# RMS norms whose scale is applied after the projection, earlier weights, and a shifted order of attention steps

### Which function is being tuned?

```python
def rms_norm(x, g):
    return x * rsqrt(mean(x * x, axis=-1) + EPS) * g

def first_block(x, ...):
    for l in range(DEPTH):                      # DEPTH = 2
        h = rms_norm(x, attn_norm_g[l])
        proj = h @ w_in[l]                      # 1024 -> 3584
        rq, rk, rv, rg, dq, dk, dv = split(proj)
        ret = rms_norm(retention_bidir(rq, rk * 64 ** -0.5, rv), ret_norm_g[l]) * silu(rg)
        dqn = rms_norm(dq, dq_norm_g[l]) * 64 ** -0.5     # per head of 64
        dkn = rms_norm(dk, dk_norm_g[l])
        da = rms_norm(diff_attention(dqn, dkn, dv, lam, slopes), diff_norm_g[l]) * (1 - lam_init)
        x = x + concatenate([ret, da]) @ w_out[l]
        h = rms_norm(x, ffn_norm_g[l])
        x = x + (silu(h @ w_gate[l]) * (h @ w_up[l])) @ w_down[l]    # hidden 2816
    return x
```

### Which lines change?

In block 1 the norm's inverse root is no longer applied to x ahead of the matmuls. The tiles that the units read are x times the gain alone, split by ScalarE and VectorE; the packing of the squares and the spreading of the inverse root are put between matmuls of the first two units; the spread result is copied to a tile `rb`, and every accumulator of the projection and of the gate and up units is multiplied by `rb` as VectorE takes it from PSUM. VectorE takes over what ScalarE copied out; in the gated MLP it multiplies the gate before and after the SiLU, which ScalarE now does in place. A SiLU is called ahead of the loop (and the loop's first turn is written out), so that the table is loaded there. At the start x, gains and weights are asked for in another order. In block 2 the loads of the first two pairs of q's weights are issued ahead of the rotary tables, one tail of head sums moves later, and the step that multiplies by the values moves from three steps back (after the transposes) to four steps back (ahead of them), in both attentions.

```diff
-POOL_TILES = {"norm": (2, 4, 6), "mix": (0, 2, 5, 3, 6), "fin2": (0, 2, 4, 6)}
+POOL_TILES = {"late": (), "norm": (2, 4, 6), "mix": (0, 2, 5, 3, 6), "fin2": (0, 2, 4, 6)}
...
-        add("norm", block=block, layer=layer, which=which, T=T)
+        add("late" if block == 1 else "norm", block=block, layer=layer, which=which, T=T)
...
+            sp.dma_start(small[:, 0:GAINS], d["small"][:, 0:GAINS]).then_inc(gains_in, 16)
...
+                        elif par:
+                            sp.wait_ge(x_in[1], 16)
...
+                        else:
+                            sp.wait_ge(x_in[3], 16)
...
                 if roped(ph):
-                    sp.wait_ge(n_xn_ready, KT * ph["norm0"])
+                    weights(dict(ph, pairs=(0, 2)))
+                    sp.wait_ge(n_xn_ready, KT * (ph["norm0"] - 2 * DEPTH))
                     sp.dma_start(s_cos[:], d["rope"][0]).then_inc(tab["rope"], 16)
                     sp.dma_start(s_sin[:], d["rope"][1]).then_inc(tab["rope"], 16)
                     sp.dma_start(s_band[:], d["band"]).then_inc(tab["swa"], 16)
                 if "weight" in ph:
-                    weights(ph)
+                    weights(dict(ph, pairs=(2, 4)) if roped(ph) else ph)
...
-                for par, k in LATE_LAST if hidden else alternate(6 if ph["T"] == S else 3):
+                order = LATE_LAST if hidden else alternate(KT if late else 6 if ph["T"] == S else 3)
+                for step, (par, k) in enumerate(order):
...
+                    if late and step == (9 if first else 3):
+                        pack_norm(ph["fresh"])
+                    if late and step == (13 if first else 10):
+                        spread_norm(ph["fresh"])
...
                     unit(ph, 0, 0, first, ends[0])
-                    unit(ph, 0, 1, first)
+                    unit(ph, 0, 1, first, ends[0])
...
-                    if k == 5:
+                    if k == (KT + 2 if ph["T"] == T2 and n == 2 else 5):
...
-            def norm(ph):
+            def pack_norm(ph):
 
                 n0, T = ph["norm0"], ph["T"]
-
                 if n0 == 0:
-                    for k in range(KT):
-                        pe.wait_ge(n_sq_ready, k + 1)
-                        for mm in pack_chunks(n_sq[k % 2], T, k == 0, k == KT - 1):
-                            mm.then_inc(n_sum, 1)
-                else:
-                    pe.wait_ge(n_added, (KT - 1) * n0)
-                    pack_chunks(n_sum_sq, T, True, False)
-                    pe.wait_ge(n_sq_ready, KT * n0 + KT - 1)
-                    pack_chunks(n_sq[0], T, False, False)
-                    pe.wait_ge(n_sq_ready, KT * n0 + KT)
-                    for mm in pack_chunks(n_sq[1], T, False, True):
-                        mm.then_inc(n_sum, 1)
-                pe.wait_ge(n_recip, n0 + 1)
-                spread_chunks(T)
+                    pe.wait_ge(mats_in, 16)
+                pe.wait_ge(n_added, (KT - 1) * (n0 + 1))
+                pack_chunks(n_sum_sq, T, True, False)
+                pe.wait_ge(n_sq_ready, KT * n0 + KT - 1)
+                pack_chunks(n_sq[0], T, False, False)
+                pe.wait_ge(n_sq_ready, KT * n0 + KT)
+                for mm in pack_chunks(n_sq[1], T, False, True):
+                    mm.then_inc(n_sum, 1)
+
+            def spread_norm(ph):
+                pe.wait_ge(n_recip, ph["norm0"] + 1)
+                spread_chunks(ph["T"])
...
-                for s in range(48 + 3):
+                for s in range(48 + 4):
                     j, b = divmod(s, 6)
                     if 2 <= s < 48:
                         score(s)
                     if j == 0 and b < 3:
                         turn_v(0, b)
+                    if s >= 4:
+                        values(s - 4)
                     if 2 <= s < 50:
                         turn(s - 2)
-                    if s >= 3:
-                        values(s - 3)
...
-                for s in range(32 + 3):
+                for s in range(32 + 4):
                     if 0 < s < 32:
                         score_swa(s)
                     if s == 1:
                         pe.wait_ge(acc_free, ph["unit0"])
                         turn_swa_v(1)
+                    if s >= 4:
+                        values(s - 4)
                     if 2 <= s < 34:
                         turn(s - 2)
-                    if s >= 3:
-                        values(s - 3)
...
+            def hi_late(ph, k):
+
+                gain = col("g_" + ph["which"], KT * ph["layer"] + k)
+                act.activation(h_hi[:, k, 0:S], xT[:, k, 0:S], ACT.Copy, scale=gain).then_inc(h_hi_ready, 1)
+
+            def root(ph):
+                act.wait_ge(n_sum, ph["chunk0"] + len(chunks(ph["T"])))
+                act.activation(n_rs[:], n_packed, ACT.Sqrt, bias=eps1[:]).then_inc(n_std, 1)
+
+            def late_end(ph, split):
+
+                n0 = ph["norm0"]
+                hi_late(ph, 0)
+                act.wait_ge(acc_free, ph["unit0"])
+                act.wait_ge(n_added, (KT - 1) * (n0 + 1))
+                act.activation(n_sq[1][:, 0:S], xT[:, KT - 1, 0:S], ACT.Square).then_inc(n_sq_ready, 1)
+                hi_late(ph, 1)
+                hi_late(ph, 2)
+                split(1)
+                for k in range(3, KT):
+                    hi_late(ph, k)
+                root(ph)
+
+            def beginning(ph):
+
+                act.wait_ge(gains_in, 16)
+                for q in range(4):
+                    act.wait_ge(x_in[q], 16)
+                    hi_late(ph, 2 * q)
+                    hi_late(ph, 2 * q + 1)
+                    if q in (0, 2):
+                        hi_part(q // 2, 16, KT)
+                act.dma_start(lam_vec[:], d["lam"]).then_inc(loaded, 16)
+                act.dma_start(silu_c[:], d["c"]).then_inc(loaded, 16)
+                act.activation(stats[:, 20:21], eps1[:], ACT.Sqrt).then_inc(table_in, 1)
+                for k in range(KT):
+                    if k >= 2:
+                        act.wait_ge(n_added, k)
+                    act.activation(n_sq[k % 2][:, 0:S], xT[:, k, 0:S], ACT.Square).then_inc(n_sq_ready, 1)
+                root(ph)
...
+                        if late and isinstance(i, int) and i * 2 + par == KT - 1:
+                            late_end(phases[phases.index(ph) + 1], split)
+                            continue
...
+                    if ph["func"] == "silu" and i == 0:
+                        act.activation(stats[:, 23:24], eps1[:], ACT.Silu)
...
+                        if ph["weight"] == "w_in":
+                            split(par)
+                            if ph["func"] == "silu":
+                                gate = dst[:, bass.ds(i * 2 + (ph["tile0"] + par), 1), 0:S]
+                                act.wait_ge(acc_free, i * 2 + (ph["unit0"] + par + 1))
+                                act.activation(gate, gate, ACT.Silu)
+                            continue
...
-                    act.activation(glu_g[:], acc[0][:, 0:S], ACT.Silu).then_inc(acc_free, 1)
+                    act.wait_ge(acc_free, f * 2 + (ph["unit0"] + 1))
+                    act.activation(glu_g[:], glu_g[:], ACT.Silu).then_inc(glu_silu, 1)
...
-                units_of(ph, body)
+                units_of(ph, body, peel=1)
...
+            def late(ph):
+
+                n0 = ph["norm0"]
+                if n0 == 0:
+                    dve.wait_ge(gains_in, 16)
+                    dve.memset(n_sum_sq[:, 0:S], 0.0).then_inc(n_added, 1)
+
+                def lo(k):
+                    dve.wait_ge(h_hi_ready, KT * ph["h0"] + k + 1)
+                    dve.scalar_tensor_tensor(out=h_lo[:, k, 0:S], in0=xT[:, k, 0:S],
+                                             scalar=col("g_" + ph["which"], KT * ph["layer"] + k),
+                                             in1=h_hi[:, k, 0:S].bitcast(F32), op0=ALU.mult, op1=ALU.subtract
+                                             ).then_inc(h_dve, 1)
+
+                def invert():
+                    dve.wait_ge(n_std, n0 + 1)
+                    dve.reciprocal(n_rs[:], n_rs[:]).then_inc(n_recip, 1)
+
+                for k in range(KT):
+                    lo(k)
+                    if k == 5 and n0:
+                        invert()
+                if n0 == 0:
+                    for k in range(KT - 2):
+                        dve.wait_ge(n_sq_ready, k + 1)
+                        dve.wait_ge(n_added, k + 1)
+                        dve.tensor_tensor(n_sum_sq[:, 0:S], n_sum_sq[:, 0:S], n_sq[k % 2][:, 0:S], ALU.add
+                                          ).then_inc(n_added, 1)
+                    invert()
+                dve.wait_ge(n_cast, ph["chunk0"] + len(chunks(S)))
+                dve.tensor_copy(halves(row(rb[:])), spread_out(S)).then_inc(n_rb, 1)
+
+            def inverted(ph):
+
+                dve.wait_ge(n_rb, ph["norm0"])
+
+            def take_proj(ph):
+
+                inverted(ph)
+
+                def take(i, par):
```

(76 more changed lines are left out.)

14 lines of the change are left out of this document (5 added, 9 removed).

### What does the profiler show before the change?

How to read it: one execution, slowest core, us unless ns; L and a number is a source line. 1 busy time by engine, 2 the same in 40 slices (tenths; PEclk the granted TensorE clock), 3 DMA queues, 4 the chain that set the end, 5 groups by cost and what they waited for, 6 DMA issues and landing times.

```text
span 3067.4 us, 46468 instructions
## 1 busy us (share of the span) xinstructions
PE 2981.4 (97%) x16904; PEld 2398.4 (78%) x16904; DVE 1585.0 (52%) x2527; ACT 1144.6 (37%) x1735; POOL 1053.2 (34%) x458
## 2 busy tenths in 40 slices
PE   8999999999999999999999999999999899999999
PEld 6866788887857788877886687888888777878887
DVE  5357654556357544554315746541553348566372
ACT  4264441223274442232226733321332227543232
POOL 3433444443433444442220023332223240244443
PEclk9999999999999999999999999999999899999999
DMA  4421343433411344431111111121111110122222
GB/s 165 142 102 38 127 151 124 147 132 104 164 60 56 125 146 131 146 124 49 48 65 42 53 42 55 62 69 56 67 64 66 56 62 8 38 86 95 91 97 101
DMA packets 78029, 272.75 MB, mean 89 GB/s; under 512 B 8160, under 2 KB 15328, under 8 KB 77792
## 3 DMA queue, kind: packets, MB, share of 16 engines
q1 hardware_dynamic: 76256, 267.09, 26.2%
q10 hardware_dynamic: 1664, 4.18, 0.4%
HBM read 269.14 MB, written 2.10 MB: 88 GB/s over the span
## 4 chain that ended last, share of the span: by engine, by line
PE 58%; issue 26%; POOL 8%; DVE 5%; ACT 2%; POOLq 0%; DMA 0%; ACTq 0%; DVEq 0%
PE ps L663 43%; POOL w_lo L556 7%; PE ps L701 4%; PE ps L1085 1%; PE ps L772 1%; PE ps L1067 1%; PE ps L814 1%; DVE s_s L2081 1%; PE ps L928 1%; PE ps L917 1%; DVE s_s L2071 1%; PE ps L952 1%; PE ps L909 1%; DVE h_lo L1701 1%; PE ps L827 1%
## 5 line engine op out<-in xcount | busy, mean ns | idle before, releaser
L556 POOL TENSOR_TENSOR w_lo<-w_raw,w_hi 128x1024 fp32r<-128x1024 f32 (+1 forms) x364 | 945.0, 2596 | 1533.6 <-ACT w_hi L1178 1533.6
L663 PE MATMUL ps<-h_hi,w_hi 128*128 128x512 f32 (+1 forms) x2816 | 953.2, 372 | 8.2 <-POOL w_lo L556 4.2
L663 PE MATMUL ps<-h_hi,w_lo 128*128 128x512 f32 (+1 forms) x2816 | 945.1, 369 | 0.0
L663 PE MATMUL ps<-h_lo,w_hi 128*128 128x512 f32 (+1 forms) x2816 | 944.1, 368 | 0.0
L1178 ACT ACTIVATE w_hi<-w_raw 128x1024 fp32r<-128x1024 f32 (+1 forms) x364 | 406.4, 1116 | 1352.0 <-PE ps L663 1229.4
L663 PEld LDWEIGHTS ps<-h_hi,w_hi 128*128 128x128 f32 x2816 | 489.4, 188 | 116.2 <-issue 12.9
L663 PEld LDWEIGHTS ps<-h_hi,w_lo 128*128 128x128 f32 x2816 | 489.1, 188 | 90.8
L663 PEld LDWEIGHTS ps<-h_lo,w_hi 128*128 128x128 f32 x2816 | 488.4, 188 | 89.4 <-issue 0.7
L1855 DVE TENSOR_SCALAR conv_y<-u_pad,small 128x770 f32<-128x770 f32 (+1 forms) x88 | 176.3, 2004 | 192.2 <-ACT u_pad L1371 192.0
L1808 DVE SCALAR_TENSOR_TENSOR xT<-ps,mod,xT 128x512 f32 (+1 forms) x72 | 45.4, 659 | 306.7 <-PE ps L663 259.9
L1634 DVE CUSTOM_DVE_ANT_0 mod_junk<-mod_w,silu_c 128x1024 f32<-128x1024 f32 x96 | 139.3, 1451 | 123.5 <-DMA mod_w<-w_mod_dram 121.6
(11 more groups left out here) (213 smaller groups left out, 3708.4 us busy)
## 6 DMA issues: line engine op xcount, KB each, us to landing
mod_w<-w_mod_dram SPq DMA_DIRECT2D x96, 512.0 KB, 3.5
w_raw<-w_gu_dram SPq DMA_DIRECT2D x88, 512.0 KB, 3.4
w_raw<-w_down_dram SPq DMA_DIRECT2D x64, 704.0 KB, 4.1
w_raw<-w_up_dram SPq DMA_DIRECT2D x88, 512.0 KB, 3.4
w_raw<-w_in_dram SPq DMA_DIRECT2D x56, 512.0 KB, 3.5
w_raw<-na_qkv_dram SPq DMA_DIRECT2D x24, 512.0 KB, 3.4
w_raw<-w_out_dram SPq DMA_DIRECT2D x16, 512.0 KB, 3.5
n_bias<-rpb_dram SPq DMA_DIRECT2D x24, 256.0 KB, 3.1
```

The source lines that it names most:

```text
L556: pool.tensor_tensor(w_lo[par][:, 0:cols], w_raw[par][:, 0:cols], w_hi[par][:, 0:cols].bitcast(F32), ALU.subtract).then_inc(w_lo_ready, 1)
L663: last = pe.matmul(acc[par][:, to:to + n], w[par][:, k * P:k * P + P], r[:, k, frm:frm + n], start=begin, stop=end)
```

### What were the times without the change?

| what | value |
|---|---|
| time, median of 3 | 3068.52 us |
| profiled execution | 3069.21 us, span 3067.4 us |
| busy | PE 2981.4 us (97%), DVE 1585.0 (52%), ACT 1144.6 (37%), POOL 1053.2 (34%) |
| granted clock over the span | 0.989 |
| table loads of ACT at L1348 and at L1178 (GLU) | 20 and 20, 1283 ns each |
| VectorE in a pair of GLU units: L1634, L1637, L1832, L1834 | means of 1451, 1656, 692 and 2396 ns |
| L663 matmul of 512 columns | mean of 372 to 397 ns by group, a new one about every 0.227 us |
| window 321 to 344 us (norm ahead of the MLP, layer 0) | PE busy 18.30 of 23.00 us, granted clock 0.93 |

### What was expected?

TensorE, busy for 97% of the span, was taken as the bound. Norms 13.5, start 4 and block 2 waits 6, less 1.5 for the sliding window attention, gave 22 us saved: 3046 us, range 3035 to 3058.

### Faster or slower?

About level: a run takes 0.19% less time than it did.

The changed kernel takes 3065.18 us (median of 20 runs, 3055.89 to 3070.35); the kernel before, in the same comparison, 3069.07 us (20 runs, 3062.54 to 3076.50). The ratio is 0.9981 with a 95% interval of 0.9974 to 0.9989: about 6 us faster (0.0019 x 3069 = 5.8; the two medians alone differ by 3.9), where 22 were forecast. The time lies outside the range that was given. Runs of one kernel spread over some 14 us, so the place of the gains and losses is read from the traces; the profiled execution (3067.06 us) has a span of 3065.1 us beside 3067.4 before.

A forecast was written before the change was run, and what follows sets the result against it.

The forecast's parts named there:

- TensorE is the bound and loses time at the norms: Block 1 norms: TensorE, busy 97% of the span, loses 9.2 us from layer to layer to chain, slow matmuls and starvation.
- each of three norms saves 4.5 us: Three norms of block 1: units need only x times gain, saving 4.5 us each, 13.5 us for three.
- the start saves 4 us: Kernel start: first real matmul waits until 17.08 us; asking for the first weights at once saves 4 us.
- the forecast 12: Kernel start: the low part of the first weights should be there by about 12 us.
- VectorE's added work costs nothing unless VectorE becomes the bound: Gated units: two more multiplications on VectorE; if it becomes the bound by 1 us per pair, 44 pairs, near 3090 us.
- the 40 table loads lie off the path: ScalarE, whole kernel: its 40 table loads lie off the path; no saving was counted for them.
- q's weights are worth 3 us and values ahead of transposes 3: Block 2: q's late weights may be 3 us of 8.5; values moved ahead fill about 3 of 4.5.
- the sliding window attention loses 1 to 2 us to a copy which waits: Block 2: VectorE takes an output ahead of its next bias and waits for later values, which may cost 1 to 2 us.

### Why was the prediction wrong?

22 us were forecast and about 6 came. The main cause: block 1, which was forecast to give 17.5 us (13.5 for three norms, 4 for the start), gave nothing and cost some 4 us. With only the block 2 parts of the change the kernel took 0.9967 of before (10 us less, where 4.5 had been forecast for them), against 0.9981 for the whole change. Two steps of the forecast failed in block 1. Its largest terms were too large: in the profiles the three norms gave 5.5 us and the start 1.1. And it put at nothing what VectorE's added work does to the loading of weights: in block 1 TensorE stood 6.2 us in five new gaps for weights that came late. The second is shown by one edit: with the two modulation products put back ahead of the first read of an accumulator in each pair of units, ScalarE's waits for weights from memory fell from 153 to 12 us, the five gaps went, and block 1 without its two mixers took 1206.9 us instead of 1210.8. But the kernel then took 0.9968 of before, the same as with block 1 unchanged. So the late weights explain some 4 us, and the greater part is that the norms and the start gave too little, of which some was spent again in that kernel on TensorE's waits for VectorE to take accumulators (1.18 us twice and 0.94).

- **That TensorE is the bound and loses time at the norms** was right: the first matmul after a norm now comes 1.3 us after the last one before it, where it came 6.4 us after.
- **That each of three norms saves 4.5 us** was the term that missed by most: they saved 1.1, 1.7 and 2.7 us, 5.5 in all instead of 13.5. Its own working gave less than it wrote: of 9.2 us lost, 1, 2 to 3 and 2 were to stay, which leaves 3.2 to 4.2 for each. The first two units had been taken tile by tile in turns, which hid the making of the tiles; now the first unit runs through all eight alone, at the pace of ScalarE and VectorE, and stands 1.65 us while a low part on VectorE runs beside GpSimd's split of weights. Packing and spreading moved but did not shrink (2.5 us). Slow matmuls follow some of the stops as before: the first two stretches took 19.05 and 19.2 us at a mean granted clock of 0.91, the third, with the same stops, 17.6 at 1.00. So 17.6 us is what the stretch costs at the full 2.4 GHz, 6.7 more than its 10.9 of matmuls. Putting that split last moved the stop to another tile (2.06 us) and left the stretch at 17.6 us.
- **That the start saves 4 us** failed in what comes after the early first matmul. It came at 10.99 us, even before the forecast 12, but the third unit came only 1.1 us earlier, behind small preparations on VectorE and a SiLU with its table loads on ScalarE, which stood in the kernel before as well. With both moved (and the products ahead), the third unit came 5.3 us earlier, and all but 0.5 us was given back when TensorE stood 4.85 us ahead of its work at 46.4 us, behind late weights.
- **That VectorE's added work costs nothing unless VectorE becomes the bound** was the other step that failed: a cost put at nothing. The forecast counted VectorE's busy time in a pair of gated units, and by that it did fit. What it did not ask was who waits for the products: SyncE's queue, with the next layer weights behind the wait. The second product went from a mean of 1656 to 2762 ns, and the gaps cost 6.2 us.
- **That the 40 table loads lie off the path** held, as far as can be seen: ScalarE is 59 us less busy and no stretch became shorter for it. They were not taken out by themselves.
- **That q's weights are worth 3 us and values ahead of transposes 3** had the right sign and was too small: 8.8 and 8.4 us. For q the forecast counted the wait of 3.57 us, but not the slow matmuls after it and a second wait of 2.01 us for a root, both gone. For the neighbourhood attention it counted TensorE's wait alone, which fell from 4.5 to 2.2 us; TensorE's weight loads also waited 12.6 us for the same probabilities and now wait 2.8 (their waits for the transposed ones rose from 0.3 to 6.6). How the 8.4 us are shared among these is open.
- **That the sliding window attention loses 1 to 2 us to a copy which waits** was right in mechanism and too small: the attention lost 7.0 us. With the copy moved behind the step's other work it took 117.1 us instead of 121.6, of which some 1.4 are slower matmuls at a lower granted clock, so the copy's wait is about 5.8; with the old order it took 114.6 and lost nothing. About 1.1 us is therefore the new order's own.
- **The 1.4 us that each mixer took more** were not forecast and do not belong to the change. A mixer is the retention and attention part of a layer of block 1. The window of the first in the kernel before, and of the second in the run with only the block 2 parts, are:

```profile
188.10:273.00 84.90, 82.72 (x569) 45.04 (x569) 62.93 (x168) 58.85 (x125) 19.21 (x19) 1.00 0.08 26
```

```profile
868.30:954.90 86.60, 84.42 (x569) 45.45 (x570) 63.04 (x168) 58.85 (x125) 19.20 (x19) 0.98 0.04 13
```

Each row is a window, its length, the busy time of PE, PEld, DVE, ACT and POOL, then the granted clock (1.00 and 0.98), DMA's share and GB/s. In the changed kernel both mixers have 0.98, with the products ahead both have 1.00. The same 569 matmuls take 1.7 us longer where a part of the window was granted 1.2 instead of 2.4 GHz, after nothing that the traces show to differ. It comes and goes from profile to profile, and with an unchanged block 1 too.

So in the two profiled executions the sum was 5.5 + 1.1 from norms and start, 17.2 from block 2, less 6.2 and 7.0 for the two new waits and some 2.7 for the clock in the mixers: 7.9, where the spans differ by 2.3. The rest of 5.6 us lies in smaller pieces: 2.7 us in the up projections of block 2's first layer, told below, about 1.0 in the matmuls behind the third unit's start, of which 12 instead of 7 came at a step of about 0.43 us, and 1.9 unnamed. Not run were the products ahead together with the old window order, and the queue's order alone (the weights asked for ahead of the modulation's row), which would test the late weights from the other side.

### What carries over to other kernels?

Before work is added to an engine that is not the bound, ask which queues wait for what stands behind it: a product that nobody needs for a millisecond held up the weights of the next layer, because one queue issues both in order. A VectorE product with two inputs in SBUF, begun while GpSimd's split ran, took here as long as the split still lasted and its own time on top (3.29 us instead of 1.23), so its place in the cycle can matter more than its length. An early start or a removed wait should be followed to the next point where the old path was met: here 5.3 us won at the third unit were all but 0.5 us gone again 17 us later. And before a gain or loss of a few microseconds is read from two profiles, compare a part that the edit leaves alone: the mixers differed by 3.1 us where the whole of block 1 differed by 7.1.

### What did the runs show of the hardware that was not expected?

A preparation of 128x4 elements took 2.29 us beside GpSimd's split, almost as long as the split (2.40 us), and in the kernel before a copy of 128x2 elements took 2.25 us beside it; a like copy away from the split takes 0.17. Whether the granted clock falls to 1.2 GHz after like stops of TensorE differs from place to place and from profile to profile: the third of the late norms in the changed kernel has a stop of 1.66 us and a mean clock of 1.00, the second a stop of 1.65 us and 0.91. A whole loop of 22 units in block 2's first MLP ran at a step of 0.353 us for each pair of matmuls in the changed kernel's profile and at 0.3465 in the one before, with a granted clock of 1.00 in both and no wait longer than 0.3 us; behind this loop the two ran alike. The slower step was there again, for this loop, in the profiles of the kernel with the copy of the window attention moved later and of the one with the second unit's weights split last, and not in the other five. It makes about 3 us in a profile, and its cause is open.
